# Rotary half exchange of a retention branch: four ScalarE copies in place of two TensorE products

**Profiler page.** How to read it: one execution, slowest core, us unless ns; L and a number is a source line. 1 busy time by engine, 2 the same in 40 slices (tenths; PEclk the granted TensorE clock), 3 DMA queues, 4 the chain that set the end, 5 groups by cost and what they waited for, 6 DMA issues and landing times.

```text
span 2663.9 us, 47379 instructions
## 1 busy us (share of the span) xinstructions
PE 2592.7 (97%) x16370; PEld 2024.5 (76%) x16370; DVE 1457.7 (55%) x2041; ACT 632.8 (24%) x1159; POOL 1485.9 (56%) x945
## 2 busy tenths in 40 slices
PE   7889999998999999999999999999999999999999
PEld 5667888876776677777888887776677777888887
DVE  7886646364566647774442424557647764443434
ACT  3332000023234414431200002234423431200002
POOL 4466666655544544556666666554444456666665
PEclk9999999999999999999999999999999999999999
DMA  4213233323211122223333333311122223233322
GB/s 152 68 44 103 88 95 93 95 84 103 87 57 50 42 93 60 78 71 97 92 95 94 95 95 108 96 57 42 50 85 68 76 72 100 90 95 94 95 94 95
DMA packets 72725, 222.67 MB, mean 84 GB/s; under 512 B 9344, under 2 KB 12544, under 8 KB 72576
## 3 DMA queue, kind: packets, MB, share of 16 engines
q1 hardware_dynamic: 72576, 220.63, 27.1%
HBM read 218.50 MB, written 2.10 MB: 83 GB/s over the span
## 4 chain that ended last, share of the span: by engine, by line
PE 89%; DVE 5%; DVEq 3%; issue 1%; DMA 1%; POOL 1%; ACT 0%; SPq 0%; ACTq 0%; POOLq 0%
PE acc L479 78%; PE bank L479 10%; DMA raw<-in_w_pg 1%; POOL w_lo L358 0%; PE bank L1057 0%; DVE z L1095 0%; DVEq L1538 0%; DVE rw_bon L1095 0%; DVEq L1275 0%; DVEq L1631 0%; DVE rw_SCB L1095 0%; DVE z_rw L1095 0%; DVE att L1293 0%; DVEq L1294 0%; DVEq L1286 0%
## 5 line engine op out<-in xcount | busy, mean ns | idle before, releaser
L358 POOL TENSOR_TENSOR w_lo<-raw,w_hi 128x1024 fp32r<-128x1024 f32 (+3 forms) x438 | 964.0, 2201 | 298.8 <-PE acc L479 277.9
L351 POOL TENSOR_SCALAR w_hi<-raw 128x1024 fp32r<-128x1024 f32 (+3 forms) x438 | 431.5, 985 | 689.2 <-PE acc L479 585.1
L479 PE MATMUL acc<-xg_hi,w_hi 128*128 128x512 f32 x2224 | 594.9, 404 | 26.8 <-POOL w_lo L358 12.6
L479 PE MATMUL acc<-xg_hi,w_lo 128*128 128x512 f32 x2224 | 587.7, 399 | 0.0
L479 PE MATMUL acc<-xg_lo,w_hi 128*128 128x512 f32 x2224 | 585.7, 399 | 0.0
L479 PEld LDWEIGHTS acc<-xg_hi,w_hi 128*128 128x128 f32 x2224 | 412.3, 189 | 145.8 <-issue 52.3
L479 PEld LDWEIGHTS acc<-xg_lo,w_hi 128*128 128x128 f32 x2224 | 416.9, 189 | 103.7 <-issue 4.8
L479 PEld LDWEIGHTS acc<-xg_hi,w_lo 128*128 128x128 f32 x2224 | 415.0, 188 | 100.0
L1095 DVE TENSOR_TENSOR x<-x,acc 128x512 f32<-128x512 f32 x104 | 71.4, 688 | 322.3 <-PE acc L479 322.0
L1910 ACT ACTIVATE ffn_act<-ffn_t 128x512 f32<-128x512 f32 x100 | 63.3, 633 | 775.7 <-DVEq L1155 619.5
L479 PE MATMUL acc<-hid_hi,w_hi 128*128 128x512 f32 x656 | 182.8, 396 | 3.8 <-POOL w_lo L358 1.6
(11 more groups left out here) (339 smaller groups left out, 2795.1 us busy)
## 6 DMA issues: line engine op xcount, KB each, us to landing
raw<-in_w_up SPq DMA_DIRECT2D x132, 512.0 KB, 3.6
raw<-in_w_down SPq DMA_DIRECT2D x48, 512.0 KB, 3.6
raw<-in_w_gate SPq DMA_DIRECT2D x48, 512.0 KB, 3.6
raw<-in_w_ret SPq DMA_DIRECT2D x32, 512.0 KB, 3.6
raw<-in_w_rw SPq DMA_DIRECT2D x28, 512.0 KB, 3.6
raw<-in_w_o SPq DMA_DIRECT2D x48, 256.0 KB, 2.6
raw<-in_w_in SPq DMA_DIRECT2D x18, 512.0 KB, 3.7
raw<-in_w_down SPq DMA_DIRECT2D x24, 384.0 KB, 3.0
```

What stands on the lines that cost most here:

```text
L351: nc.gpsimd.tensor_scalar(w_hi[:, s, 0:n], raw[:, s, 0:n], 1.0, 0.0, ALU.mult, ALU.add).then_inc(w_half[s], 1)
L358: nc.gpsimd.tensor_tensor(w_lo[:, s, 0:n], raw[:, s, 0:n], bits(w_hi[:, s, 0:n]), ALU.subtract).then_inc(w_split[s], 1)
L479: return nc.tensor.matmul(o, a, b, start=first, stop=last, skip_group_check=shared)
```

**Timings so far.**

| what | value |
|---|---|
| time, median of 3 runs (lowest to highest) | 2666.18 us (2661.59 to 2668.07) |
| profiled execution: time / span | 2665.71 / 2663.9 us |
| TensorE (PE) busy | 2592.7 us, 97% |
| VectorE (DVE) busy | 1457.7 us, 55% |
| GpSimd (POOL) busy | 1485.9 us, 56% |
| ScalarE (ACT) busy | 632.8 us, 24% |
| mean granted TensorE clock | 0.994 |
| chain that ended last | PE 89%, DVE 5%, DVEq 3% |
| 1025 to 1050 us (one retention block) | PE 25.00, DVE 18.94, ACT 9.56, POOL 11.03 us busy |

**Computes.**

```python
def _rotary(x, pos):
    half = HEAD_DIM_2 // 2
    inv_freq = 1.0 / (ROPE_BASE ** (jnp.arange(half, dtype=jnp.float32) * 2.0 / HEAD_DIM_2))
    ang = pos.astype(jnp.float32)[:, None] * inv_freq[None, :]
    cos, sin = jnp.cos(ang)[:, None, :], jnp.sin(ang)[:, None, :]
    x1, x2 = x[..., :half], x[..., half:]
    return jnp.concatenate([x1 * cos - x2 * sin, x2 * cos + x1 * sin], axis=-1)

def retention(q, k, v, gate):
    ...
    qh = _rotary(q.reshape(B, T, H, d).astype(jnp.float32), pos)
    kh = _rotary(k.reshape(B, T, H, d).astype(jnp.float32), pos) * (d ** -0.5)
    ...
    s = jnp.einsum('bnihd,bnjhd->bnhij', qc, kc) * dmat
    inner = jnp.einsum('bnhij,bnjhe->bnihe', s, vc)
    ...
    o = _rms((inner + cross).reshape(B, T, H, d)).reshape(B, T, RET_WIDTH)
    o = o * jax.nn.silu(gate.astype(jnp.float32))
```

**Change tried.** The product with the permutation matrix and its constant are removed. ScalarE now writes the exchanged rows of queries and keys into an SBUF buffer `turned`, by four copies of 32 partitions by 1024 elements for each block: the first block's in the tail of the RWKV part, the others' after the block before has been rotated. VectorE reads `turned` where it read the two PSUM banks. The buffer lies over two feed-forward tiles that are reordered for it.

```diff
-    swap = np.where(i % HD < half, i + half, i - half)
-    c["swap"] = (swap[:, None] == i[None, :]) * 1.0
...
-RETAT = [("swap", (P,)), ("cos", (T,)), ...
+RETAT = [("cos", (T,)), ...
...
-        for name in ("sq", "t", "act", "h"):
+        for name in ("t", "act", "sq", "h"):
             ffn[name], h_at = place("ffn_" + name, (T,))
+        turned, _ = place("rt_turned", (8, P), offset=h_at - 4 * T)
...
-                def rotate(n):
-
-                    after(s3, "rev", n)
-                    mm(bank[0][:], K["swap"][:], tile_of(z_rt, 0, 4, n), True, True)
-                    mm(bank[1][:], K["swap"][:], tile_of(z_rt, 4, 4, n), True, True).then_inc(s3["sw"], 1)
-
...
-                rotate(0)
                 for n in range(NT):
...
                     if n < NT - 1:
-                        rotate(n + 1)
                         values(n + 1)
...
                     tt(rt["t1"][:], tile_of(z_rt, 0, 4, n), cosn)
                     after(s3, "sw", n)
-                    tt(rt["t2"][:], r3(bank[0][:], 4), sinn)
+                    tt(rt["t2"][:], turned[:, 0:4, :], sinn)
                     dve.drain()
                     tt(rt["qr"][:], rt["t1"][:], rt["t2"][:], ALU.add)
                     dve.drain()
                     tt(rt["t1"][:], tile_of(z_rt, 4, 4, n), cosn)
-                    tt(rt["t2"][:], r3(bank[1][:], 4), sinn)
+                    tt(rt["t2"][:], turned[:, 4:8, :], sinn)
...
+                def turn(n):
+
+                    for g in range(4):
+                        to, frm = slice(g * HD // 2, (g + 1) * HD // 2), slice((g ^ 1) * HD // 2, ((g ^ 1) + 1) * HD // 2)
+                        last = fn(turned[to, :, :], tile_of(z_rt, 0, 8, n)[frm, :, :], ACT.Copy)
+                    last.then_inc(s3["sw"], 1)
+
                 def spread(j):

                     act.drain()
                     fn(rw["Lr"][:], z_rw[:, 4 + j, :], ACT.Square).then_inc(s2["ysq"], 1)
+                    if j == 3:
+                        turn(0)
                     after("yvar", j, 1, 1)
...
                     gate_sigmoid(2 * n)
+                    if n < NT - 1:
+                        after(s3, "rot", n)
+                        turn(n + 1)
                     table(LOG_EXP)
```

More of the change, by code:

```diff
@@ L103 @@
         ("ident64", (CH,)), ("reset64", (T,))]
-RETAT = [("swap", (P,)), ("cos", (T,)), ("sin", (T,)), ("xi", (4, P)), ("dmat", (2, 4, P)), ("zeta", (8,)), ("cdecay", (4,)),
+RETAT = [("cos", (T,)), ("sin", (T,)), ("xi", (4, P)), ("dmat", (2, 4, P)), ("zeta", (8,)), ("cdecay", (4,)),
          ("atmask", (NT, 2 * P))]
```

**Estimate beforehand.** It took TensorE, 97% busy, as the bound, with VectorE level around the rotation. 2666 us plus 10 (8 in six transitions, 2 in first blocks), less a kinder alignment, gave about 2674 us, range 2655 to 2685.

**Effect.** New time over old: 1.0126, so slower.

| | before | after |
|---|---|---|
| time, median (lowest to highest) | 2667.12 us (2661.59 to 2668.97, 4 runs) | 2700.32 us (2699.56 to 2701.81, 4 runs) |
| span of the profiled execution | 2663.9 us | 2698.5 us |
| mean granted TensorE clock | 0.994 | 0.988 |

The changed kernel takes 1.0126 times as long, 95% interval 1.0114 to 1.0138: 33.2 us slower.

The account below looks back on a forecast made before the run.

Parts of the forecast that it names:

- what it named second: Around the rotation: TensorE's earlier slots release GpSimd's 2.4 us split about 1.7 us sooner, delaying VectorE's SBUF-sourced products; 10 us in sum.
- the 13.8 us of removed products: Two products per block hold TensorE 1.72 us; eight such calls make 13.8 us, at most 2652.4 us, not expected to be kept.
- The 2 to 3 us that the forecast left as a saving: About 0.35 us per block can be saved before TensorE waits for VectorE to free accumulator 1.
- the large split would come 1.7 us sooner and block VectorE: The 2.4 us split moves from 1025.51 to near 1023.8 us, before `y_lo`, which ends at 26.7 to 27.4, not 25.67.
- The stands: Next slot 0.7 to 1.9 us later, 1.3 on average over six transitions, 8 us; each layer's first block 1 us, together 2.
- a kinder alignment: An unsized gain taken off the sum 2666 + 10 us to reach about 2674 us.
- ScalarE's copies stay off the path: ScalarE is idle for most of the stretch around the rotation and takes the copies off the path; no cost was given.

**Why the prediction was right in direction and wrong in size.**

It forecast 2674 us (2655 to 2685), 7 to 8 us slower, and gave "slower by over 0.3%" a chance of 0.48; the change cost 33.2 us (2700.32 us), outside the range. The main cause is what it named second: TensorE reaches its slots 1.7 us earlier, that releases GpSimd's weight splits earlier, and they fall on VectorE's products with both sources in SBUF. TensorE then stands 3.4 to 4.1 us in each of eight blocks, 30.0 us in all, and works at half its clock behind every stand, which the forecast did not count. Held back until VectorE had passed, the splits let the changed kernel run in 2664.56 us instead of 2700.32.

- **That the 13.8 us of removed products would not be kept: right.** VectorE's list between emptying one accumulator and freeing the other took 12.40 us before, TensorE's own way between them 13.0 us. Even with the splits out of the way TensorE stood 0.66 to 1.25 us in each block, 7.8 us in all, and only 2.4 us of 13.8 were left, within the noise (ratio 0.9991, 0.9982 to 1.0001); the other 3.6 us are not assigned. The 2 to 3 us that the forecast left as a saving fit this.
- **That the large split would come 1.7 us sooner and block VectorE: right in the cause, too small in the size.** It came 1.71 us sooner, counted from the product that forms the sums over the heads of the block before. It met the product with the gate and not, as forecast, the low part of y. By then VectorE had lost 0.9 us more than before to other work of GpSimd that also came earlier: a cosine product took 1.63 us for 0.69 beside a small split, and the product with the root 1.33 for 0.69 beside the copy that makes the high part of the large weight. The gated product started 0.06 us after the split and lost 2.14 us. The cast of y, which that copy had held up before (1.22 us for 0.43), lost nothing. So the list grew by 2.29 us, from 12.40 to 14.69, where the low part of y was forecast to end 1.0 to 1.7 us later. The Trainium skill's page "SBUF — State Buffer", section "Who interferes with whom", says that VectorE and GpSimd share one port pair under an exclusive lock, and that a VectorE instruction with at most one SBUF input outside its two-port modes does not contend. The trace agrees: the gated product, both sources in SBUF, took 2.83 us and ended 0.55 us after the split, while the product that frees accumulator 1, with one source in PSUM, took 0.68 us beside a split in the kernel before.
- **The stands: mis-sized.** The forecast had the next slot 1.3 us later on average (0.7 to 1.9) in each of six transitions between blocks, and the first block of each layer 1.0 us later. With 1.72 us saved each time that means stands of 3.0 and 2.7 us, 23.6 us in all. Measured were 3.4 to 4.0 us in the transitions and 4.1 us in the first blocks, 30.0 us in all: 6.4 us more. The slots came 2.0 to 2.3 us later, outside the stated 0.7 to 1.9. Another 2 us were taken off the sum for "a kinder alignment", with no row behind them, and no run showed such a gain.
- **The clock: a term that the sum lacked.** The prediction priced each stand at its length only. In the 2.5 us behind a stand of 3.44 us TensorE's granted clock was 0.50, that is 1.2 instead of 2.4 GHz. The weight slot behind it took 4.24, 5.25 and 4.42 us in three blocks where it took 2.89 before, and the scores and the slot of the first block 6.80 instead of 4.48 us: 7.6 us in the first layer, 8.1 us by the same rows in the second, 15.7 us in all. With the removed products put, unread, into the stands, 1.7 to 2.4 us of each stand remained, the slots started as late as in the changed kernel, and the time fell by 12.35 us to 2687.97. Three of the eight stands were still followed by half the clock, 4.6 us by the same rows, so the rows give 11.1 of the 12.35 us to the clock. The Trainium skill's page "TensorE: Matmul & The Clock Gate", section "Part 1: The HAM clock gate (the "warmup" mystery)", has 1.2 GHz as the idle and 2.4 GHz as the busy state; the rows show just these two around each stand.
- **That ScalarE's copies stay off the path: right.** With the products run again at their old place and all copies kept, the kernel took 2671.45 us. What was added costs 4.5 us there; 3 of them show as a list of VectorE that is 0.5 us longer in six transitions, because a sine product that reads SBUF now meets work of GpSimd (1.10 us for 0.68). With the copies written to PSUM and read from there the kernel still took 2696.32 us.

The sum by rows: stands 30.0, less 13.8 saved, plus 15.7 for the clock makes 31.9 of the measured 33.2 us. The remaining 1.3 us are not assigned.

**To carry to other kernels.**

When one engine is busy 97% of the time and another runs level with it beside it, list both engines' work between the same two marks before counting on a saving: the saving ends where the other's list ends. Work taken out also moves every release behind it, so look at what the released engine (here GpSimd's splits) will then meet, and if it is in the way, hold it back on the event that ends the sensitive stretch. Price a stand of TensorE at its length plus the slower products behind it: here nearly 16 us of clock came on top of 30 us of stands, while stands of 0.66 to 1.25 us left the clock at 1.00.

**What the hardware showed.**

- Behind every stand of 3.0 to 4.1 us, sixteen in the changed kernel and the one with copies in PSUM, came slower products (up to 2.08 us for sixteen that took 1.16 before); in one of them, after 3.01 us, only from the fifth product on (1.17 us for the first four, 1.83 for the next). With the products put into the stands, four stands of 1.7 us kept the clock, two of 2.12 us did not, and one of 2.36 us kept it in the first layer while its twin in the second did not (four products in 2.06 us instead of 1.19). So the length of a stand near 2 us does not settle it alone.
- A VectorE product with both sources in SBUF that started while GpSimd was at a split ended some 0.55 us after GpSimd's instruction (alone it takes 0.69 us). It was so for cosine, sine, root, gate and sum products, beside low parts of 1.3 to 2.8 us and also beside the one-source copies that make the high parts (0.7 to 1.4 us). A product that was already running when GpSimd started kept its 0.69 us, as the sum for the keys in the changed kernel's second block, which started at 1024.58 us, beside a copy that started at 1024.80 and took 1.39 us for 1.05.
